# Up projection with stationary weights: the order of 512- and 256-column matmuls inside a slab

## The chip, the cores and the metric

One core of a Trainium2 chip. The metric is the device time of one execution in microseconds (us), the median of three runs for the kernel before. The trace is of one more execution, taken by the hardware profiler.

## The reference

A decoder trunk of two layers, 256 tokens, model width 2048, all in float32. Each layer has a token mixer, a cross attention into 256 memory tokens and a gated MLP, each between two RMS norms. The part that matters here is the MLP:

```python
def conv_ffn(h, w_up, conv_w, conv_b, w_down):
    S = h.shape[1]
    u = h @ w_up                      # (256 x 2048) @ (2048 x 11264)
    up = jnp.pad(u, ((0, 0), (CONV_WIDTH - 1, 0), (0, 0)))
    u = conv_b + conv_w[0] * up[:, 0:S] + conv_w[1] * up[:, 1:S + 1] + conv_w[2] * up[:, 2:S + 2]
    g, val = u[..., :D_FF], u[..., D_FF:]
    return (jax.nn.silu(g) * val).astype(h.dtype) @ w_down
```

## The kernel before, in words

**Precision.** TensorE works on float32 data in the type fp32r. To keep the accuracy, each operand is split in a high part (hi, rounded) and a low part (lo = value - hi). A product is the sum of three: hi x hi, lo x hi and hi x lo.

**Slabs.** All weights stream through a ring of four slots. A slab is 256 rows (two contraction tiles of 128, `SLAB_KT = 2`) by 512 columns, 512 KB. SyncE (SP) issues its DMA into `raw` once the slot is free (L332), ScalarE (ACT) writes `w_hi` (L435), VectorE (DVE) writes `w_lo` (L858), both two slabs ahead (`AHEAD`), and TensorE (PE) waits for `lo_ready` at the head of the slab and adds 1 to `slab_used` with its last matmul. The order of work on every engine is written out by hand, slab by slab.

**Two ways to multiply.** In most projections (`half_slab`, L1415 to L1424) the activations are stationary and the weights move: per contraction tile and half of the tokens three matmuls of 512 columns, at L1421, L1422 and L1423. The down projection is of this kind, with `hid_hi` and `hid_lo` as activations.

In the up projection a *group* is 8 slabs: 512 output columns over the whole contraction of 16 tiles. The first group of a layer is of the kind above. The other 21 groups of each layer (of 22) are *turned* (`slab_turned`, L1434 to L1450): the weights are stationary, four blocks of 128 columns each (f = 0 to 3), and the activations move. The result comes out transposed, each block in a PSUM bank of its own. The tile `a_hl` holds, for each contraction tile, the hi part of 256 tokens and next to it the lo part, so one matmul of 512 columns with `w_hi` computes hi x hi into the left half of the bank and hi x lo into the right half (L1443 for the first contraction tile, which clears the bank, L1447 for the others). One matmul of 256 columns with `w_lo` and the hi part adds lo x hi to the right half (L1444). So each contraction tile takes four matmuls of each kind, and a slab eight of each. ACT and DVE add the two halves once the group is done.

The two groups of a pair use different banks: `acc[:, 0]` and the two banks of `tp`, or `acc[:, 1]` and the two of `aux` (`u_banks`). Before a group PE waits until the banks have been read from the group before the last (`u_free`). `up_pair` runs two groups. During the up projection ACT and DVE also evacuate the banks (L780 and the lines around L1260), apply the three-tap convolution (L794, L1278, L1286), SiLU (L802) and the split of the product (L806, L1303).

**Other places named later.** In layer 1 the forget gate's projection (L1589 to L1591) runs matmuls of 256 columns that move `a_hl`, over stationary tiles of 16 columns. Transposes of 128 x 128 go through L1455.

The order of the three matmul statements in `slab_turned`:

```python
if kt == 0:
    pe.matmul(bank, w_hi[:, slot, j, cols], both, start=True, stop=False)
last = pe.matmul(bank[:, SEQ:2 * SEQ], w_lo[:, slot, j, cols], a_hi[:, kt, :], ...)
if kt:
    last = pe.matmul(bank, w_hi[:, slot, j, cols], both, ...)
```

Of the kernel before, what the change touches and what calls it, by code (L numbers as in the profile page):

```python
# [37 lines left out]
P = 128  # L38
D = 2048
SEQ = 256  # L40
HALF = 2
KT = D // P
# [7 lines left out]
SLAB_KT = 2  # L50
# [35 lines left out]
def build(nc, x, mem, positions, w_in_ab, w_out_ab, w_in_c, b_f, w_out_c,  # L86
# [5 lines left out]
    with ctx:  # L92
# [6 lines left out]
        def place(name, shape, dtype=F32, at=None):  # L99
            size = 4 * int(np.prod(shape[1:]))  # L100
            offset = cursor[0] if at is None else at
            if at is None:
                cursor[0] += (size + 31) // 32 * 32
                assert cursor[0] <= base + ARENA, (name, cursor[0] - base, ARENA)
            return nc.alloc_sbuf_tensor_at(name, shape, dtype, offset=offset)
# [3 lines left out]
        w_hi = place("w_hi", [P, RING, SLAB_KT, N], F32R)  # L109
        w_lo = place("w_lo", [P, RING, SLAB_KT, N], F32R)  # L110

        a_at = cursor[0]
        a_hl = place("a_hl", [P, KT, 2, SEQ], F32R)
        a_hi, a_lo = a_hl[:, :, 0, :], a_hl[:, :, 1, :]
# [116 lines left out]
        def stat(row, a, b):  # L231
            return stats[:, row, a:b]
# [72 lines left out]
        def u_banks(par):  # L305

            side = (tp, aux)[par]
            return (acc[:, par, 0, :], acc[:, par, 1, :], side[:, 0, :], side[:, 1, :])
# [10 lines left out]
        def m_out(h):  # L319

            return (tp if h < 2 else aux)[:, h % 2, 0:SEQ]
# [1089 lines left out]
        def _(pe):  # L1411
            def half_slab(h, slot, par, k0, kts, hi, lo, ready=None):


                rows = slice(h * P, (h + 1) * P)  # L1415
                o = acc[:, par, h, :]
                for j in range(SLAB_KT):
                    kt = k0 + j
                    if ready:
                        pe.wait_ge(ready[0], ready[1] + j)  # L1420
                    pe.matmul(o, hi[:, kt, rows], w_hi[:, slot, j, :], start=(kt == 0), stop=False)  # L1421
                    pe.matmul(o, hi[:, kt, rows], w_lo[:, slot, j, :], start=False, stop=False)  # L1422
                    last = pe.matmul(o, lo[:, kt, rows], w_hi[:, slot, j, :], start=False, stop=(kt == kts - 1))  # L1423
                return last  # L1424
# [8 lines left out]
            def slab_turned(n, slot, par, k0):  # L1433


                pe.wait_ge(lo_ready, n + 1)
                for j in range(SLAB_KT):
                    kt = k0 + j
                    for f, bank in enumerate(u_banks(par)):
                        cols = slice(f * P, (f + 1) * P)  # L1440
                        both = a_hl[:, kt].rearrange("p a b -> p (a b)")
                        if kt == 0:
                            pe.matmul(bank, w_hi[:, slot, j, cols], both, start=True, stop=False)  # L1443
                        last = pe.matmul(bank[:, SEQ:2 * SEQ], w_lo[:, slot, j, cols], a_hi[:, kt, :],  # L1444
                                         start=False, stop=False)
                        if kt:
                            last = pe.matmul(bank, w_hi[:, slot, j, cols], both,  # L1447
                                             start=False, stop=(kt == KT - 1))
                last.then_inc(slab_used, 1)

            def transposes(dst, src, tiles, done):
# [83 lines left out]
            for L in range(LAYERS):  # L1535
# [39 lines left out]
                for vg in range(4):  # L1575
# [5 lines left out]
                    for s in range(GS):  # L1581
                        if s == 3 and vg == 0:
                            qk_turn(7, 1)
                        if L and vg == 1 and s == 4:
# [8 lines left out]
                            for h in range(HALF):  # L1593
                                last = pe.matmul(aux[0:HEADS, 1, h * P:(h + 1) * P],
                                                 stat(1, h, h + 1).to_broadcast([P, HEADS]), ident[:],
                                                 start=True, stop=True)
# [85 lines left out]
                for g in range(D_GROUPS):  # L1682
                    y_free(mix, g)
                    for s in range(GS):
                        if g == 0:
# [11 lines left out]
                            if s == 5:  # L1697

                                pe.wait_ge(*LV(L, "tables_landed", 96))
                                for t in range(CW + 1):  # L1700
                                    last = pe.transpose(tp[:, 0, t * FF_TILES:(t + 1) * FF_TILES], conv_in[:, t, :],
                                                        ident[0:FF_TILES, 0:FF_TILES])
# [46 lines left out]
                for h in range(HALF):  # L1749
                    for s in (GS - 2, GS - 1):  # L1750
# [5 lines left out]
                        last = half_slab(h, s % RING, 1, SLAB_KT * s, KT, m_hi, m_lo)  # L1756
# [5 lines left out]
                for b in range(HALF):  # L1762
                    pe.wait_ge(*LV(L, ("m_ev_a", "m_ev_d")[b], 3))
                    for h in range(MEM_HEADS):
                        pe.wait_ge(*LV(L, "mp_st", h + 1))
                        last = pe.matmul(m_out(h), mv_sb[:, b, h * P:(h + 1) * P], mprobT[:, h, b * SEQ:(b + 1) * SEQ],
                                         start=(b == 0), stop=(b == 1))
# [37 lines left out]
                def up_pair(i, n, first):  # L1805
                    for q in range(GS if first else 0, 2 * GS):
                        if q % GS == 0:
                            u_free(i * 2 + q // GS)
                        if first and q == GS + 1:
                            row_turn()  # L1810
                        if first and q == GS + 3:
                            u_turn()
                        slab_turned(n + q, q % RING, q // GS, SLAB_KT * (q % GS))
# [63 lines left out]
```

## Time and profile before

| | |
|---|---|
| runs | 2504.85, 2505.92, 2506.89 us; median 2505.92 |
| profiled execution | 2505.45 us, its span 2503.6 us |
| instructions in the span | 35035, of them 12502 matmuls and 12502 weight loads |
| PE, PE's weight loads | busy 99% and 84% |
| VectorE, ScalarE, GpSimd | busy 62%, 51%, 1% |
| TensorE's granted clock, mean | 0.999 |
| DMA | 462.04 MB, mean 185 GB/s |
| turned groups of the up projection | about 533 to 1008 us (layer 0), 1781 to 2256 us (layer 1) |

The span is the time from the first to the last instruction of the profiled execution; its own device time is 1.9 us longer. Weight loads (PEld) overlap with matmuls. The ends of matmuls are modelled, and each is recorded as lasting until its data has gone through the array, so consecutive matmuls overlap in the record; the step from start to start tells how fast the stream goes.

### The profile page before, as it was taken

The page shows a single profiled execution, that of the slowest core. Times are in us where ns is not written, and L with a number is a line of the kernel's source. Part 1 is how long each engine was busy: PE and PEld are TensorE (multiplying, and loading weights), DVE is VectorE, ACT ScalarE, POOL GpSimd, SP SyncE. Part 2 cuts the span into 40 slices and gives each one's busy share as a digit, 9 for nine tenths or more (in the row PEclk, how much of TensorE's full clock was granted, in tenths as well). Part 3 has the DMA queues.
Part 4 walks back from the last instruction along what each step waited for, and adds up shares of the span by engine and source line. Part 5 has one row for each costly group of instructions (what it writes and reads, how often), then busy time and mean ns, then how long its engine had stood idle before and what let it go on. Part 6 is the DMA issues. An engine that isn't in the chain of part 4 may idle for free.

```text
span 2503.6 us, 35035 instructions
## 1 busy us (share of the span) xinstructions
PE 2483.4 (99%) x12502; PEld 2094.7 (84%) x12502; DVE 1560.2 (62%) x2173; ACT 1276.0 (51%) x1845; POOL 34.1 (1%) x92
## 2 busy tenths in 40 slices
PE   8999999999999999999999999999999999999998
PEld 7888888888888888888888888888888888888887
DVE  5555665677767677544564446566777776775444
ACT  6444554665555555434454455556655555554443
POOL 0000000000000000000000000000000000000000
PEclk9999999999999999999999999999999999999999
DMA  7656455556556665666566564455566566656665
GB/s 238 191 183 198 159 159 177 174 170 194 180 182 189 188 181 184 214 198 198 181 203 187 176 194 138 163 173 177 172 183 197 174 190 185 192 178 213 193 189 168
DMA packets 243113, 462.04 MB, mean 185 GB/s; under 512 B 17032, under 2 KB 19016, under 8 KB 243016
## 3 DMA queue, kind: packets, MB, share of 16 engines
q1 hardware_dynamic: 237384, 450.27, 57.6%
q10 hardware_dynamic: 5632, 10.49, 1.3%
q8 instruction: 60, 0.98, 0.2%
q14 instruction: 37, 0.30, 0.0%
HBM read 458.60 MB, written 2.10 MB: 184 GB/s over the span
## 4 chain that ended last, share of the span: by engine, by line
PE 95%; DVE 2%; ACT 1%; DMA 1%; issue 0%; POOL 0%; DVEq 0%; SPq 0%; POOLq 0%; ACTq 0%
PE acc L1421 18%; PE acc L1423 18%; PE acc L1422 18%; PE acc L1447 12%; PE acc L1444 6%; PE aux L1447 6%; PE tp L1447 6%; PE aux L1444 3%; PE tp L1444 3%; DVE w_lo L858 1%; PE tp L1455 1%; PE tp L1630 1%; PE acc L1443 1%; PE acc L1655 1%; ACT w_hi L435 0%
## 5 line engine op out<-in xcount | busy, mean ns | idle before, releaser
L858 DVE TENSOR_TENSOR w_lo<-raw,w_hi 128x1024 fp32r<-128x1024 f32 x848 | 1022.7, 1222 | 699.2 <-ACT w_hi L435 697.8
L435 ACT ACTIVATE w_hi<-raw 128x1024 fp32r<-128x1024 f32 x848 | 869.0, 1054 | 440.7 <-PE acc L1423 370.6
L1421 PE MATMUL acc<-w_hi,a_hl 128*128 128x512 f32 x1216 | 484.2, 398 | 4.2 <-DVE a_hl L885 4.0
L1423 PE MATMUL acc<-w_hi,a_hl 128*128 128x512 f32 x1216 | 475.4, 391 | 0.0
L1422 PE MATMUL acc<-w_lo,a_hl 128*128 128x512 f32 x1216 | 474.5, 390 | 0.0
L1447 PE MATMUL acc<-a_hl,w_hi 128*128 128x512 f32 x1260 | 473.1, 398 | 0.0
L1444 PE MATMUL acc<-a_hl,w_lo 128*128 128x256 f32 x1344 | 377.6, 281 | 0.0
L1447 PEld LDWEIGHTS acc<-a_hl,w_hi 128*128 128x128 f32 x1260 | 236.7, 188 | 56.5
L1421 PE MATMUL acc<-w_hi,hid_hi 128*128 128x512 f32 x704 | 274.0, 389 | 0.0
L1423 PE MATMUL acc<-w_hi,hid_lo 128*128 128x512 f32 x704 | 273.9, 389 | 0.0
L1422 PE MATMUL acc<-w_lo,hid_hi 128*128 128x512 f32 x704 | 273.9, 389 | 0.0
L1421 PEld LDWEIGHTS acc<-w_hi,a_hl 128*128 128x128 f32 x1216 | 228.9, 188 | 51.2 <-DVE w_lo L858 5.8
L1423 PEld LDWEIGHTS acc<-w_hi,a_hl 128*128 128x128 f32 x1216 | 228.8, 188 | 49.1
L1422 PEld LDWEIGHTS acc<-w_lo,a_hl 128*128 128x128 f32 x1216 | 229.3, 189 | 44.4
L1444 PEld LDWEIGHTS acc<-a_hl,w_lo 128*128 128x128 f32 x1344 | 253.8, 189 | 3.9
L1447 PE MATMUL aux<-a_hl,w_hi 128*128 128x512 f32 x660 | 247.8, 398 | 0.0
L1447 PE MATMUL tp<-a_hl,w_hi 128*128 128x512 f32 x600 | 225.3, 398 | 0.0
L1444 PE MATMUL aux<-a_hl,w_lo 128*128 128x256 f32 x704 | 197.7, 281 | 0.0
L1444 PE MATMUL tp<-a_hl,w_lo 128*128 128x256 f32 x640 | 179.5, 280 | 0.0
L1422 PEld LDWEIGHTS acc<-w_lo,hid_hi 128*128 128x128 f32 x704 | 132.2, 188 | 27.5
L1423 PEld LDWEIGHTS acc<-w_hi,hid_lo 128*128 128x128 f32 x704 | 132.2, 188 | 27.4
L1421 PEld LDWEIGHTS acc<-w_hi,hid_hi 128*128 128x128 f32 x704 | 132.2, 188 | 27.2
(200 smaller groups left out, 2234.6 us busy)
## 6 DMA issues: line engine op xcount, KB each, us to landing
raw<-in_w_up SPq DMA_DIRECT2D x352, 512.0 KB, 3.9
raw<-in_w_down SPq DMA_DIRECT2D x176, 512.0 KB, 4.6
raw<-in_w_in_ab SPq DMA_DIRECT2D x96, 512.0 KB, 4.2
raw<-in_w_in_c SPq DMA_DIRECT2D x96, 512.0 KB, 4.4
raw<-in_w_out_ab SPq DMA_DIRECT2D x32, 512.0 KB, 4.7
raw<-in_w_out_c SPq DMA_DIRECT2D x32, 512.0 KB, 4.6
raw<-in_w_mk SPq DMA_DIRECT2D x16, 512.0 KB, 4.0
raw<-in_w_mq SPq DMA_DIRECT2D x16, 512.0 KB, 4.0
```

Source lines behind the costliest of these rows:

```text
L435: act.activation(w_hi[:, s], raw[:, s], ACT.Copy).then_inc(hi_ready, 1)
L858: dve.tensor_tensor(w_lo[:, s], raw[:, s], w_hi[:, s].bitcast(F32), ALU.subtract).then_inc(lo_ready, 1)
L1421: pe.matmul(o, hi[:, kt, rows], w_hi[:, slot, j, :], start=(kt == 0), stop=False)
L1422: pe.matmul(o, hi[:, kt, rows], w_lo[:, slot, j, :], start=False, stop=False)
L1423: last = pe.matmul(o, lo[:, kt, rows], w_hi[:, slot, j, :], start=False, stop=(kt == kts - 1))
L1443: pe.matmul(bank, w_hi[:, slot, j, cols], both, start=True, stop=False)
L1444: last = pe.matmul(bank[:, SEQ:2 * SEQ], w_lo[:, slot, j, cols], a_hi[:, kt, :], start=False, stop=False)
L1447: last = pe.matmul(bank, w_hi[:, slot, j, cols], both, start=False, stop=(kt == KT - 1))
L1455: last = pe.transpose(dst(j, h), src(j, h), ident[:])
L1630: last = pe.matmul(o, qkT[:, q, t * P:(t + 1) * P], qkT[:, k, 0:b - a], start=True, stop=(L == 0))
L1655: pe.matmul(o, v_sb[:, 0, cols], probT[:, h % 2, 0:SEQ], start=True, stop=False)
```

## The change

Inside a slab all eight matmuls with `w_hi` (512 columns) are issued first, over both contraction tiles and the four blocks, and then all eight with `w_lo` (256 columns). The bank is cleared by the first of them as before, and the last matmul of the slab, which signals `slab_used`, is now one of 256 columns. The separate statement for the first contraction tile goes away.

```diff
                 pe.wait_ge(lo_ready, n + 1)
                 for j in range(SLAB_KT):
                     kt = k0 + j
+                    both = a_hl[:, kt].rearrange("p a b -> p (a b)")
                     for f, bank in enumerate(u_banks(par)):
-                        cols = slice(f * P, (f + 1) * P)
-                        both = a_hl[:, kt].rearrange("p a b -> p (a b)")
-                        if kt == 0:
-                            pe.matmul(bank, w_hi[:, slot, j, cols], both, start=True, stop=False)
-                        last = pe.matmul(bank[:, SEQ:2 * SEQ], w_lo[:, slot, j, cols], a_hi[:, kt, :],
-                                         start=False, stop=False)
-                        if kt:
-                            last = pe.matmul(bank, w_hi[:, slot, j, cols], both,
-                                             start=False, stop=(kt == KT - 1))
+                        pe.matmul(bank, w_hi[:, slot, j, f * P:(f + 1) * P], both, start=(kt == 0), stop=False)
+                for j in range(SLAB_KT):
+                    kt = k0 + j
+                    for f, bank in enumerate(u_banks(par)):
+                        last = pe.matmul(bank[:, SEQ:2 * SEQ], w_lo[:, slot, j, f * P:(f + 1) * P], a_hi[:, kt, :],
+                                         start=False, stop=(kt == KT - 1))
                 last.then_inc(slab_used, 1)
```

## Rows read from the trace of the kernel before

**Rows 1.** The page, busy us, share of the span, instructions

```profile
PE 2483.4 (99%) x12502; PEld 2094.7 (84%) x12502; DVE 1560.2 (62%) x2173; ACT 1276.0 (51%) x1845; POOL 34.1 (1%) x92
```

**Rows 2.** Stretches by time; the first line names the columns

```profile
core 0: us, PE busy (x) PEld busy (x) DVE busy (x) ACT busy (x) POOL busy (x), PEclk, DMA share, GB/s
...
623.40:668.60 45.20, 45.20 (x258) 39.21 (x257) 32.20 (x40) 23.73 (x30) 0.00 (x0) 1.00 0.61 186
...
1030.00:1100.00 70.00, 70.00 (x310) 57.97 (x309) 32.45 (x29) 28.72 (x30) 0.00 (x0) 1.00 0.67 215
```

**Rows 3.** Waits, 540 to 1029 us: total us, times, longest

```profile
ACT u_val L780 <- PE aux L1447: 51.0, 11, 4.7
...
SPq L332 <- DVE w_lo L858: 384.2, 173, 6.2
```

**Rows 4.** Timeline of PE, heads of a group and of the second after it: start us, us, what

```profile
601.79 0.39 PE L1443 MATMUL acc<-a_hl,w_hi 128*128 128x512 f32 x1
...
647.00 0.39 PE L1443 MATMUL acc<-a_hl,w_hi 128*128 128x512 f32 x1
```

**Rows 5.** Timeline of PE, down projection, first and last of 28

```profile
1099.83 0.39 PE L1421 MATMUL acc<-w_hi,hid_hi 128*128 128x512 f32 x1
...
1105.95 0.39 PE L1421 MATMUL acc<-w_hi,hid_hi 128*128 128x512 f32 x1
```

**Rows 6.** The page, costliest groups: busy us, mean ns | idle before

```profile
L1447 PE MATMUL acc<-a_hl,w_hi 128*128 128x512 f32 x1260 | 473.1, 398 | 0.0
L1444 PE MATMUL acc<-a_hl,w_lo 128*128 128x256 f32 x1344 | 377.6, 281 | 0.0
...
L1421 PE MATMUL acc<-w_hi,hid_hi 128*128 128x512 f32 x704 | 274.0, 389 | 0.0
...
L1444 PEld LDWEIGHTS acc<-a_hl,w_lo 128*128 128x128 f32 x1344 | 253.8, 189 | 3.9
```

**Rows 7.** Timeline of PE, a group's head and its first tile border

```profile
691.98 0.40 PE L1447 MATMUL aux<-a_hl,w_hi 128*128 128x512 f32 x1
692.22 0.39 PE L1443 MATMUL acc<-a_hl,w_hi 128*128 128x512 f32 x1
692.45 0.28 PE L1444 MATMUL acc<-a_hl,w_lo 128*128 128x256 f32 x1
692.56 0.40 PE L1443 MATMUL acc<-a_hl,w_hi 128*128 128x512 f32 x1
...
693.50 0.28 PE L1444 MATMUL tp<-a_hl,w_lo 128*128 128x256 f32 x1
693.62 0.28 PE L1444 MATMUL acc<-a_hl,w_lo 128*128 128x256 f32 x1
693.74 0.40 PE L1447 MATMUL acc<-a_hl,w_hi 128*128 128x512 f32 x1
```

**Rows 8.** Timeline of PE, forget gate, first and 46th matmul

```profile
1468.10 0.28 PE L1589 MATMUL aux<-a_hl,wf_hi 128*16 128x256 f32 x1
...
1473.37 0.28 PE L1589 MATMUL aux<-a_hl,wf_hi 128*16 128x256 f32 x1
```

**Rows 9.** Timeline of the weight loads at the places of rows 7

```profile
691.99 0.19 PEld L1443 LDWEIGHTS acc<-a_hl,w_hi 128*128 128x128 f32 x1
...
693.51 0.19 PEld L1444 LDWEIGHTS acc<-a_hl,w_lo 128*128 128x128 f32 x1
693.62 0.19 PEld L1447 LDWEIGHTS acc<-a_hl,w_hi 128*128 128x128 f32 x1
693.74 0.19 PEld L1444 LDWEIGHTS acc<-a_hl,w_lo 128*128 128x128 f32 x1
```

**Rows 10.** One line's instructions, L1444 and L1590: ns min/median/max

```profile
L1444 PE MATMUL tp<-a_hl,w_lo x640: 274/281/284, 557.9 to 2233.5; 128*128 128x256 f32 x160
...
L1590 PEld LDWEIGHTS aux<-a_hl,wf_lo x16: 93/94/96, 1468.1 to 1473.4; 128*16 128x16 f32 x16
```

**Rows 11.** Timeline of PE, eight transposes merged: start, us from first to last

```profile
1441.76 1.03 PE L1455 MATMUL tp<-ident,qk_stage 128*128 128x128 f32 x8
```

## Prediction

> **What bounds the kernel now.** I read the page's busy times first: TensorE (PE) is busy for 2483.4 of 2503.6 us, with 12502 matmuls and as many weight loads; VectorE and ScalarE are at 62% and 51% [rows 1]. The reader should see that whatever shortens PE's stream shortens the kernel, and nothing else can. But "busy" here is no measure of speed: matmuls overlap, each lasts some 0.39 us while the next starts 0.23 us later. So all costs below are pitches, from the start of one matmul to the start of the next, and not durations.
>
> The stretches by time come second. In a steady pair of groups of the up projection (623.4 to 668.6) PE is busy 45.20 of 45.20 us, DVE 32.20, ACT 23.73, and the granted clock is 1.00, the 2.4 GHz level [rows 2]. The waits come third: in the up projection of layer 0 the list has no wait of PE at all; ACT waits for PE, and the DMA queue (SP) waits 384.2 us for slabs to be split by DVE, whose own order follows PE [rows 3]. Everything that feeds PE is ahead of it and held back by it.
>
> Then the pace. A group (8 slabs) starts with an L1443, found in the timeline at 601.79 and, two groups on, at 647.00 [rows 4]. That is 45.21 / 2 = 22.605 us a group, 2.826 us a slab, and, with 64 pairs of a 512- and a 256-column matmul in a group, **353.2 ns a pair**. The down projection runs 512-column matmuls alone: 27 of them from 1099.83 to 1105.95, **226.7 ns each** [rows 5]. The page gives the same difference in durations: 389 ns there, 398 ns for L1447 here [rows 6]. The durations are modelled, but they move with the pitches, so the 9 ns are in the pitch as well: 226.7 + 9 = 236 ns for a 512-column matmul in the alternating order, which leaves 353.2 - 236 = 117 ns for a 256-column one. The timeline agrees to its 10 ns (0.23 to 0.24 and 0.11 to 0.12) [rows 7].
>
> **The change, part by part.**
>
> What stays: per slab 8 matmuls of 512 columns and 8 of 256, the same 16 weight loads, the same operands, one wait at the head and one signal from the slab's last matmul. In slabs other than the first of a group the order was 256, 512, 256, 512, ...; now 8 of 512 run, then 8 of 256. No DMA and no instruction of ACT, DVE, POOL or SP is added or moved. Each layer has 22 groups, and all but the first go by this function: 42 groups, **336 slabs**. (L1444 into acc, half of its banks, has 1344 = 336 x 4 records [rows 6].)
>
> *The 512-column matmuls.* Seven of the eight now follow one of their own kind; the first follows a 256. Price of one that follows its own kind: 226.7 ns, by the down projection [rows 5]. There the moving operand is a weight tile and here it is the activation tile a_hl, so I looked for the same with a_hl: the one place is the group's head, where L1443 follows L1447. It starts at 692.22, lasts 0.39 and not 0.40, and the next starts 0.23 later [rows 7]; its twins at 601.79 and 647.00 last 0.39 too [rows 4]. For the first of the eight I keep an alternating value, at the low end of the 0.23 to 0.24 us seen: 233 ns. Sum: 233 + 7 x 226.7 = 1820 ns, against 8 x 236 = 1888 now. Bounds: all at 226.7 (1814) and all at 236 (1888).
>
> *The 256-column matmuls.* Runs of them have two near rows. At the border from the first to the second contraction tile of a group two L1444 stand in a row: starts 693.50, 693.62, 693.74, so 0.12 and 0.12 [rows 7]. And the forget gate's matmuls (L1589 to L1591) are a run of 256-column matmuls that also move a_hl, with smaller weights (16 columns): 45 steps from 1468.10 to 1473.37, 117.1 ns each [rows 8]. That equals the 117 of the alternating order. I take 8 x 117.1 = 937 ns, less 4 ns for the first, which follows a 512 after 512s as at 692.45, where the step is 0.11: 933 ns. Bounds: half the down projection's pitch, 8 x 113.3 = 906 ns, and, above, 8 x 120 = 960 if a long run with full weights settles at the upper of the two steps seen. (A bound much higher is the slower rival, below.)
>
> *Weight loads.* A load lasts 189 ns in the record [rows 6], longer than a 256-column pitch. In the alternating order a short matmul always has a long neighbour; in the new one eight loads must go at a 117 ns step. The rows say that they can: at the border just named three loads start at 693.51, 693.62 and 693.74 [rows 9], each 0.19 us long by record, overlapping, and no matmul is late. I cost this at nothing. The cover is PE's ability to have loads in flight together; without it I price it as the slower rival.
>
> *The wait at the head.* The load that carries the slab's wait stood behind a 512 and now stands behind a 256. At the group's head, where two waits stand (this one and that for free PSUM banks), the load of L1443 starts at 691.99, 0.01 us after the matmul before it (691.98), like every other load [rows 9]; a wait already met delays nothing. Taken as nothing. Upper bound: the load becomes exposed by 189 - 117 = 72 ns a slab, 336 x 72 ns = 24 us. Below: nothing to gain, as nothing is lost there now.
>
> *The other engines.* A slab 2.6% shorter asks DMA for 186 x 1.027 = 191 GB/s; 215 is served at 1030 to 1100 [rows 2]. DVE goes from 71% to 73% of the stretch. PSUM banks and slab slots come free at the same instruction, the last of the slab or group. Nothing. The halves' accumulators get their low-part addition later inside the slab, but nobody reads before the group's end.
>
> *Sum.* New slab 1820 + 933 = 2753 ns; old 2826; saved 73 ns. The first slab of a group has four pairs in the order 512, 256 already and is otherwise the same, so I use one number: 336 x 0.073 = **24.5 us**, 1.0%. The profiled execution took 2505.45 us (span 2503.6, the rest lies outside); the median of the runs is 2505.92, 0.5 above. From the median: 2505.9 - 24.5 = 2481.4, say 2481. Favourable bounds: 1814 + 906 = 2720, 106 ns saved, 35.6 us, 2470. Unfavourable bound of the 256s alone: 2780, 46 ns, 15.5 us, 2490.
>
> A rule that would have it otherwise: from the rows, the same 512-column matmul costs 227 or 236 ns according to its neighbours [rows 5 to 7]. The Trainium skill, "TensorE: Matmul & The Clock Gate", section "Back-to-back issue gap", gives the warm gap as the column count over 2.4 plus 2.5 ns, with nothing in it of the neighbour; as an estimate from that page a slab would take 8 x (215.8 + 109.2) = 2600 ns in either order, and the change would move nothing. By that rule; the trace has 2826, and does not agree.
>
> **The rivals.**
>
> *Partial gain.* The penalty does not come from alternating as such, but from some phase between moving and loading: the short run settles at 120 to 124 ns, or the first 512s of each run keep their 236. For it: the durations of L1444 spread from 274 to 284 inside one steady pattern, so the penalty has a rhythm that I cannot derive [rows 10]. Against: the forget gate's long run averages 117.1. With the 256s at 122 the slab is 1820 + 976 = 2796, 30 ns saved, 10 us: 2496. Between 2487 and 2500.
>
> *No change.* The 236 belongs to the moving operand, not to the order: moving a_hl costs 0.46 ns a column (236/512, 117.1/256 in both orders), moving a weight tile 0.443 (226.7/512). For it: exactly this ratio, and that the forget gate's run moves a_hl at 117.1 with no alternation at all. Against: the L1443 at each group's head moves a_hl and has the fast 0.39 and 0.23 [rows 4, 7]. Time: 2506. A gap by column count alone, as in the skill's section named above, would have the same effect.
>
> *Slower: the loads limit the short run.* If only a pair or so of loads can be in flight and a longer run falls back to one load after the other, the 256s go at up to the load's 189 ns: 8 x 189 + 1820 = 3332, 506 ns more a slab, 170 us, 2676. It decides from (2826 - 1820)/8 = 126 ns on; at 130 the kernel is 11 us slower. For it: no row shows more than two full-weight 256s in a row, and the forget gate's loads are of 16 columns and last 94 ns [rows 10]. Against: three overlapping loads at a 0.12 step [rows 9], and the transposes, each with its own 128-column load, keep up too: eight take 1.03 us, and with 0.27 for the last that is 0.76 / 7 = 0.109 a step [rows 11].
>
> **How the numbers follow.** Full gain 0.62 (2481, from 2470 to 2490 by the bounds). Partial gain 0.15 (2490 to 2500). No change 0.13 (2506). Slower 0.10. What a measurement of this kernel can tell from no change is about 0.2%, 5 us, 15 ns a slab; all of full and partial lie beyond it. So faster 0.77, same 0.13, slower 0.10. The two gaining cases hold 0.77, so a range of 8 in 10 must reach into "no change": from 2469 to 2507, which leaves the slower case out.
>
> **What would show it.** Right: in the down projection nothing moves; in the up projection the groups start 22.02 us apart; the 512s' mean duration falls from 398 to about 390 and that of the 256s stays at 281; loads inside the short run start 0.117 apart; PE waits for nobody. Wrong: 512s at 398 in the middle of their run (then it is a_hl that costs); 256s at 0.13 us or more from start to start (loads); a gap ahead of each slab's first matmul (the wait); PE idle with DVE's w_lo as releaser (supply).

## The result and the profile after

The changed kernel took 2496.4 us in the median (2494.73 to 2497.19, 6 runs), the kernel before 2506.09 (2504.85 to 2506.89, 6 runs) beside it: a ratio of 0.9961, 95% interval 0.995 to 0.9972. It is faster, by 9.7 us; 24.5 had been forecast.

The page after, first its span and busy times, then the costliest groups that answer to [rows 1] and [rows 6] (L1441 is now the line of the long matmuls, L1445 that of the short ones; busy us, mean ns | idle before):

```profile
span 2495.4 us, 35035 instructions
...
PE 2474.3 (99%) x12502; PEld 2097.6 (84%) x12502; DVE 1560.6 (63%) x2173; ACT 1278.3 (51%) x1845; POOL 32.9 (1%) x92
...
L1441 PE MATMUL acc<-a_hl,w_hi 128*128 128x512 f32 x1344 | 420.4, 394 | 0.0
L1421 PE MATMUL acc<-w_hi,hid_hi 128*128 128x512 f32 x704 | 274.1, 389 | 0.0
...
L1445 PE MATMUL acc<-a_hl,w_lo 128*128 128x256 f32 x1344 | 268.4, 282 | 0.0
```

The down projection (L1421 on hid_hi) is where it was. The long matmuls of the up projection fell from 398 to 394 ns in `acc`, and the short ones rose from 281 to 282. PE is idle before neither of them. The stretches of time, same columns as [rows 2]:

```profile
623.40:668.60 45.20, 45.20 (x260) 39.75 (x259) 32.22 (x40) 23.79 (x30) 0.00 (x0) 1.00 0.61 191
```

PE is busy throughout, the granted clock is 1.00 as before (2.4 GHz), DMA moves the 191 GB/s that had been worked out, and the list of waits in the up projection of layer 0 has none of PE, as before. So all that happened is a change of pace inside PE's stream. One slab in the timeline of PE (pairs of matmuls merged: start, us from the first's start to the second's end):

```profile
700.57 0.63 PE L1441 MATMUL acc<-a_hl,w_hi 128*128 128x512 f32 x2
701.04 0.62 PE L1441 MATMUL tp<-a_hl,w_hi 128*128 128x512 f32 x2
701.50 0.62 PE L1441 MATMUL acc<-a_hl,w_hi 128*128 128x512 f32 x2
701.96 0.61 PE L1441 MATMUL tp<-a_hl,w_hi 128*128 128x512 f32 x2
702.41 0.40 PE L1445 MATMUL acc<-a_hl,w_lo 128*128 128x256 f32 x2
702.64 0.40 PE L1445 MATMUL tp<-a_hl,w_lo 128*128 128x256 f32 x2
702.88 0.40 PE L1445 MATMUL acc<-a_hl,w_lo 128*128 128x256 f32 x2
703.12 0.40 PE L1445 MATMUL tp<-a_hl,w_lo 128*128 128x256 f32 x2
703.36 0.63 PE L1441 MATMUL acc<-a_hl,w_hi 128*128 128x512 f32 x2
```

A slab is 703.36 - 700.57 = 2.79 us. The long ones take 1.84 (1.82 forecast), the short ones 0.95 (0.933 forecast). Read pair by pair: the first three pairs of long ones take 0.47, 0.46 and 0.46, the last 0.45, and two short ones 0.23 once and then 0.24. Timeline rows are rounded to 10 ns, so from here on I also give steps from the trace's starts in whole ns, medians over the 336 slabs. A group has eight slabs, and their medians are the same to 1 ns whichever slab of the group one takes:

```
position in the slab   1    2    3    4    5    6    7    8    sum (means)
8 of 512 columns      233  236  228  233  231  227  227  227   1842
8 of 256 columns      113  119  120  120  120  120  120  120    953
```

Together 2794 ns on the mean against the 2826 of a steady group before, 31.6 ns less, and 336 x 0.0316 = 10.6 us. That is a little too much, because not every slab before took 2826. Summed over all 336 turned slabs, the steps come to 948.3 us before and 938.9 after: 9.5 us less, next to the 9.7 us measured.

The 1.1 us between the two sums is worth a look. In the kernel before, 19 of a layer's 21 turned groups take 22.61 us each, but the first takes 22.42 (the transposes that stand between its slabs not counted) and the second 22.20, in both layers and with the same order of matmuls. Timeline of PE before, in the second turned group, two long matmuls 36 pairs apart:

```profile
560.23 0.39 PE L1447 MATMUL acc<-a_hl,w_hi 128*128 128x512 f32 x1
...
572.71 0.39 PE L1447 MATMUL acc<-a_hl,w_hi 128*128 128x512 f32 x1
```

12.48 / 36 is 346.7 ns a pair, or 2773 ns a slab, where the steady groups behind it take 353.2 and 2826 [rows 4]. The first group's last four slabs, behind its transposes, go at 2773 ns too, and the pace of 2826 sets in at the head of the third group and stays. So the alternating order has two paces, and the faster one is below what the changed kernel reaches.

### The profile page after: what moved, and what is told of

Same layout as the page of the kernel before. It is cut to its first block, busy times and chain, and to the rows that moved or that the text cites. A ratio compares the mean times of both kernels' runs of the same rounds, so it can differ in the third digit from the quotient of the medians.

```text
span 2495.4 us, 35035 instructions
## 1 busy us (share of the span) xinstructions
PE 2474.3 (99%) x12502; PEld 2097.6 (84%) x12502; DVE 1560.6 (63%) x2173; ACT 1278.3 (51%) x1845; POOL 32.9 (1%) x92
## 4 chain that ended last, share of the span: by engine, by line
PE 95%; DVE 2%; ACT 1%; DMA 1%; issue 0%; POOL 0%; DVEq 0%; SPq 0%; POOLq 0%; ACTq 0%
PE acc L1421 18%; PE acc L1423 18%; PE acc L1422 18%; PE acc L1441 12%; PE aux L1441 6%; PE acc L1445 6%; PE tp L1441 6%; PE aux L1445 3%; PE tp L1445 3%; DVE w_lo L858 1%; PE tp L1453 1%; PE tp L1628 1%; PE acc L1653 1%; ACT w_hi L435 0%; DMA g_post<-in_g_mem_post 0%
## 5 line engine op out<-in xcount | busy, mean ns | idle before, releaser
L1421 PE MATMUL acc<-w_hi,a_hl 128*128 128x512 f32 x1216 | 484.2, 398 | 3.7 <-DVE a_hl L885 3.6
L1423 PE MATMUL acc<-w_hi,a_hl 128*128 128x512 f32 x1216 | 475.6, 391 | 0.0
L1441 PE MATMUL acc<-a_hl,w_hi 128*128 128x512 f32 x1344 | 420.4, 394 | 0.0
L1421 PE MATMUL acc<-w_hi,hid_hi 128*128 128x512 f32 x704 | 274.1, 389 | 0.0
L1423 PE MATMUL acc<-w_hi,hid_lo 128*128 128x512 f32 x704 | 273.9, 389 | 0.0
L1421 PEld LDWEIGHTS acc<-w_hi,a_hl 128*128 128x128 f32 x1216 | 228.9, 188 | 51.0 <-DVE w_lo L858 5.3
L1423 PEld LDWEIGHTS acc<-w_hi,a_hl 128*128 128x128 f32 x1216 | 228.8, 188 | 49.0
L1445 PE MATMUL acc<-a_hl,w_lo 128*128 128x256 f32 x1344 | 268.4, 282 | 0.0
L1441 PEld LDWEIGHTS acc<-a_hl,w_hi 128*128 128x128 f32 x1344 | 231.2, 190 | 28.9
L1445 PEld LDWEIGHTS acc<-a_hl,w_lo 128*128 128x128 f32 x1344 | 231.0, 190 | 26.2
L1441 PE MATMUL aux<-a_hl,w_hi 128*128 128x512 f32 x704 | 218.1, 391 | 0.0
L1441 PE MATMUL tp<-a_hl,w_hi 128*128 128x512 f32 x640 | 198.2, 390 | 0.0
L1441 PEld LDWEIGHTS aux<-a_hl,w_hi 128*128 128x128 f32 x704 | 132.2, 188 | 30.2
L1423 PEld LDWEIGHTS acc<-w_hi,hid_lo 128*128 128x128 f32 x704 | 132.2, 188 | 27.4
L1421 PEld LDWEIGHTS acc<-w_hi,hid_hi 128*128 128x128 f32 x704 | 132.2, 188 | 27.2
L1441 PEld LDWEIGHTS tp<-a_hl,w_hi 128*128 128x128 f32 x640 | 120.2, 188 | 27.5
```

The lines of the kernel that those rows point to most:

```text
L1441: pe.matmul(bank, w_hi[:, slot, j, f * P:(f + 1) * P], both, start=(kt == 0), stop=False)
L1445: last = pe.matmul(bank[:, SEQ:2 * SEQ], w_lo[:, slot, j, f * P:(f + 1) * P], a_hi[:, kt, :], start=False, stop=(kt == KT - 1))
```

## The experiments

Beside each set of runs the kernel before was timed again; its medians lay between 2505.5 and 2506.2 us. The code cuts are shortened: `...` stands for what is left as it was.

**Does the moving operand cost, or the mix of widths?** All 16 matmuls 512 columns wide; what is computed in addition is lo x lo:

```diff
-last = pe.matmul(bank[:, SEQ:2 * SEQ], w_lo[...], a_hi[:, kt, :], ...)
+last = pe.matmul(bank, w_lo[...], a_hl[:, kt].rearrange("p a b -> p (a b)"), ...)
```

> The low-part matmuls are 512 columns wide as well (they add lo x lo, which the reference has and the kernel before leaves out), so the run is uniform in width while weights, banks and moving operand stay those of the up projection. If the width's change is what costs: 16 x 226.7 = 3627 ns a slab from the first to the last, about 336 x (3.627 - 2.826) = 269 us more, 2775 us. If moving a_hl costs 236 a matmul whatever the neighbours (the 'no change' rival of the prediction): 3776 ns, 2825 us.

Measured: 2779.63 us (a single run). Timeline of PE, the end of one slab, now also of 512 columns, and the first half of the next:

```profile
701.36 0.61 PE L1445 MATMUL acc<-a_hl,w_lo 128*128 128x512 f32 x2
701.82 0.62 PE L1445 MATMUL tp<-a_hl,w_lo 128*128 128x512 f32 x2
702.27 0.62 PE L1441 MATMUL acc<-a_hl,w_hi 128*128 128x512 f32 x2
702.72 0.61 PE L1441 MATMUL tp<-a_hl,w_hi 128*128 128x512 f32 x2
703.18 0.62 PE L1441 MATMUL acc<-a_hl,w_hi 128*128 128x512 f32 x2
703.63 0.62 PE L1441 MATMUL tp<-a_hl,w_hi 128*128 128x512 f32 x2
```

Each pair takes 0.45 to 0.46 us. In whole ns the median step is 227 in every position of the slab, the mean 226.7 (227.7 at the head), and the slab takes 3628 ns. The same `a_hl`, the same weights and banks run at the down projection's pace once the width is uniform. The rival "no change" (the 236 belongs to `a_hl`) is refuted.

**What does a uniform run of 256 columns cost?** Each long matmul is cut in two of 256, but for the first contraction tile of a group:

```diff
-pe.matmul(bank, w_hi[...], both, start=(kt == 0), stop=False)
+for b in range(2):
+    pe.matmul(bank[:, b * SEQ:(b + 1) * SEQ], w_hi[...], a_hl[:, kt, b, :], start=False, stop=False)
```

> Each long matmul is cut in two of 256 columns (with the same weights loaded twice), but for the first contraction tile of a group. A slab is then 24 matmuls of 256 columns with nothing to settle from. If a uniform run of 256 with full loads steps at 120.0 ns whatever came before, as inside the changed kernel's short run: 24 x 120 = 2880 ns, about 336 x (2.880 - 2.826) = 18 us more than before, some 2524 us. By the forget gate's step of 117.1 (the prediction's term): 2810 ns, 5 us less than before, 2501 us. If 113.3, half the down projection's step, were to be had: 2720 ns, 2470 us.

Measured: 2522.12 us (a single run). Timeline of PE, 4 and 2 merged:

```profile
700.24 0.64 PE L1445 MATMUL acc<-a_hl,w_hi 128*128 128x256 f32 x4
700.72 0.64 PE L1445 MATMUL tp<-a_hl,w_hi 128*128 128x256 f32 x4
701.20 0.64 PE L1445 MATMUL acc<-a_hl,w_hi 128*128 128x256 f32 x4
701.68 0.64 PE L1445 MATMUL tp<-a_hl,w_hi 128*128 128x256 f32 x4
702.16 0.40 PE L1450 MATMUL acc<-a_hl,w_lo 128*128 128x256 f32 x2
```

From 700.24 to 702.16 there are 16 steps: 120.0 ns each. So 120 is the price of a 256-column matmul with 128 columns of weights among its own kind, and neither the forget gate's 117.1 nor half of 226.7. (In cycles of 2.4 GHz the two uniform prices are 544 = 512 + 32 and 288 = 256 + 32. Their sum, 226.7 + 120.0 = 346.7 ns, is also the faster of the two paces of the alternating order.)

**Is 120 ns the time of a weight load?** The short matmuls made narrower or wider, in the changed order:

```diff
-last = pe.matmul(bank[:, SEQ:2 * SEQ], w_lo[...], a_hi[:, kt, :], ...)
+last = pe.matmul(bank[:, SEQ:SEQ + 224], w_lo[...], a_hi[:, kt, 0:224], ...)   # 224; 192 likewise
+last = pe.matmul(bank[:, SEQ - 32:2 * SEQ], w_lo[...], both[:, 0:288], ...)    # 288
```

> The changed order, with the low-part matmuls 224 columns wide instead of 256 (the last 32 tokens get no lo x hi term). Theory 'load limit': 120 ns is what a weight load of 128 columns takes, so the step inside the short run stays at 120 ns, slab 2793 ns or a little more, about 2496 us. Theory 'fixed price': a matmul in a uniform run costs (columns + 32) / 2.4 ns, which gives 226.7 for 512 and 120.0 for 256; the step falls to 106.7, slab 2793 - 8 x 13.3 = 2687 ns, 2461 us. Theory 'rate' (0.443 ns a column plus 6.7 ns): 105.9, about the same as the fixed price.

> The changed order, with the low-part matmuls 288 columns wide (32 columns too many, which go into the left half of the bank and falsify it). Theory 'load limit': the stream of 288 columns takes 288 x 0.4427 = 127.5 ns, longer than a 120 ns load, so the step is 127.5 and the long matmuls behind the run lose their penalty too (226.7 from the first one): slab 8 x 127.5 + 8 x 226.7 = 2834 ns. Theory 'fixed price': 133.3 a step, and the long ones keep 233, 236, 228, 233, 231: slab 2793 + 8 x 13.3 = 2900 ns. Times: about 2510 against 2532 us.

> The changed order with the low-part matmuls 192 columns wide (the last 64 tokens get no lo x hi term). At 224 columns the short run stepped at 112.2 ns on the mean, between the 106.7 of a fixed price per matmul and the 120 of a load limit. If 112 is what a load of 128 columns takes, the step at 192 columns stays at 112 (within 2 ns). If the price is columns plus 32 to 45 cycles, it falls to 93 to 99 ns.

Measured (a single run each): 224 columns 2475.82 us, 192 columns 2472.85, 288 columns 2533.39. The short run of one slab at 192 columns, timeline of PE, then of its weight loads (two merged):

```profile
703.36 0.36 PE L1445 MATMUL acc<-a_hl,w_lo 128*128 128x192 f32 x2
703.56 0.39 PE L1445 MATMUL tp<-a_hl,w_lo 128*128 128x192 f32 x2
703.78 0.39 PE L1445 MATMUL acc<-a_hl,w_lo 128*128 128x192 f32 x2
704.01 0.38 PE L1445 MATMUL tp<-a_hl,w_lo 128*128 128x192 f32 x2
704.23 0.65 PE L1441 MATMUL acc<-a_hl,w_hi 128*128 128x512 f32 x2
```

```profile
703.47 0.30 PEld L1445 LDWEIGHTS tp<-a_hl,w_lo 128*128 128x128 f32 x2
703.69 0.30 PEld L1445 LDWEIGHTS acc<-a_hl,w_lo 128*128 128x128 f32 x2
703.91 0.30 PEld L1445 LDWEIGHTS tp<-a_hl,w_lo 128*128 128x128 f32 x2
704.14 0.30 PEld L1441 LDWEIGHTS acc<-a_hl,w_hi 128*128 128x128 f32 x2
```

From the second short matmul on (it starts at 703.36 + 0.086, the first one's step in whole ns) the step is (704.23 - 703.446) / 7 = 112 ns, and the loads go from 703.47 to 704.14 in 6 steps of 112. At 224 columns, a sixth more work, it is 112 as well (mean of the last seven). So there is a floor at 112 ns that the width of the moving operand no longer moves, though one load lasts 0.19 us in the record (0.30 for two that overlap). That the weight loads set this floor is likely but not shown, since no run changed their width. It is no floor for every load of 128 columns: in the kernel before, transposes that move 88 columns load 128 columns of weights each, and three of those loads take 0.29 us in all, with a step of 75 to 80 ns from one matmul to the next:

```profile
351.09 0.29 PEld L1701 LDWEIGHTS tp<-ident,conv_in 88*128 88x128 f32 x3
```

The Trainium skill, "TensorE: Matmul & The Clock Gate", section "LDWEIGHTS (loading the stationary operand)", puts a load at its column count over 1.2, an estimate of 107 ns here; the trace's step of 112 is near it, that of 75 to 80 behind L1701 lies below it, and the recorded duration of 188 to 192 is not the load's share of the stream.

So 256 columns at 120 stand above this floor. 288 columns stepped at 131.4 ns on the mean, nearer to the fixed price of 133.3 than to the 127.5 of a load limit at 120. Their slab took 2904 ns where the fixed price had 2900, but that is in part luck: the short ones took 1051 ns and not 1059, and the long ones behind them 1853 and not 1842, as they did not settle at 227 (means of 230 to 234 in the eight positions). "Load limit at 120" fails on both sides, and the fixed price fails below 256 columns and is about 2 ns too high at 288.

**Does the slowness behind the short run depend on what is multiplied?** The changed kernel's own trace tells. Where the up projection ends, it goes from its short run straight to the down projection, with other operands, lines and banks. Timeline of PE there, and 2.8 us later:

```profile
1004.80 0.40 PE L1445 MATMUL aux<-a_hl,w_lo 128*128 128x256 f32 x2
1005.04 0.40 PE L1421 MATMUL acc<-w_hi,hid_hi 128*128 128x512 f32 x1
1005.28 0.40 PE L1422 MATMUL acc<-w_lo,hid_hi 128*128 128x512 f32 x1
1005.51 0.39 PE L1423 MATMUL acc<-w_hi,hid_lo 128*128 128x512 f32 x1
1005.74 0.40 PE L1421 MATMUL acc<-w_hi,hid_hi 128*128 128x512 f32 x1
1005.97 0.39 PE L1422 MATMUL acc<-w_lo,hid_hi 128*128 128x512 f32 x1
1006.21 0.39 PE L1423 MATMUL acc<-w_hi,hid_lo 128*128 128x512 f32 x1
...
1007.79 0.39 PE L1421 MATMUL acc<-w_hi,hid_hi 128*128 128x512 f32 x1
...
1008.47 0.39 PE L1421 MATMUL acc<-w_hi,hid_hi 128*128 128x512 f32 x1
```

Five steps from 1005.04 take 1.17 us (5 x 226.7 = 1.13); three from 1007.79 take 0.68. In whole ns the steps are 233, 236, 228, 233, 231, 226, 227: the sequence of the up projection's slabs to 1 ns, and in layer 1 to 1 ns again. It is the history of PE's own stream that sets it, not the operands. The kernel before says the same with its two paces: one order and the same tiles, at 2773 or 2826 ns a slab.

**Is it the number of switches?** Runs of four, two and three in place of eight, all with the same 16 matmuls:

```diff
+for r in range(0, 8, 4):                         # runs of 4; or of 2; or (0, 3), (3, 6), (6, 8)
+    for j, f in order[r:r + 4]: pe.matmul(... w_hi ..., 512 columns)
+    for j, f in order[r:r + 4]: last = pe.matmul(... w_lo ..., 256 columns)
```

> Runs of four: 4 matmuls of 512 columns, then 4 of 256, twice a slab. Theory 'switch': what costs is the change from short to long matmuls; after it the next five 512-column matmuls step at 233, 236, 228, 233, 231 ns instead of 226.7, and a run of 256-column ones steps at 113 once and then at 120. Then a slab has 4 x 2 long ones at 233, 236, 228, 233 and 2 x (113 + 119 + 120 + 120): 1860 + 944 = 2804 ns, which is 22 ns under the order before: 336 x 0.022 = 7.5 us, about 2498.6 us, 2 us slower than the changed kernel. Rival 'alternation only' (any order but the strict alternation gives the same pace): 2793 ns as in the changed kernel, 2496.4 us.

> Runs of two: 2 matmuls of 512 columns, then 2 of 256, four times a slab. Theory 'switch': 4 x (233 + 236 + 113 + 119) = 2804 ns a slab, as with runs of four, about 2498.6 us. If every switch costs the same whatever the run's length (a fixed price a switch, from 2826 ns with eight and 2793 with one: 4.7 ns each), 2807 ns and 2499.6 us. Rival 'alternation only': 2793 ns, 2496.4 us.

> Runs of three, three and two in each slab (3 long, 3 short, 3 long, 3 short, 2 long, 2 short). Runs of two took 2788 ns a slab, of four 2807, of eight 2794, so the number of switches does not set the time. Theory 'settling' by the steps seen behind a switch (233, 236, 228 long; 113 to 117, 119, 118 short): 2 x (697 + 351) + 233 + 231 + 113 + 119 = 2792 ns, 2495 us. If instead the price goes by the number of switches of the runs measured there is no value that fits all three; I then expect anything from 2788 to 2807, and only learn that it cannot be told beforehand.

Measured, with the step of a turned slab in the profile:

```
run length    slab ns   median us                          ratio to before (95%)
1 (before)      2826    2505.5 to 2506.2   (2773 ns in the second turned group of a layer)
2               2788    2494.23, again 2494.35, 2494.54     0.9952 (0.9935 to 0.9969)
3, 3, 2         2798    2497.35                             0.9967 (0.9955 to 0.998)
4               2807    2501.27                             0.9981 (0.9972 to 0.9991)
8 (changed)     2794    2496.4, again 2496.03               0.9961 (0.995 to 0.9972)
```

For each the slab's step accounts for the time, but it does not fall with the number of switches. My expectation for runs of two (2804 ns, 2 us slower than the changed kernel) missed, those for four (2804) and three (2792) were 3 and 6 ns off. In runs of two the short ones step at 113, 119, 116 and 113, that is, they never get as far as 120, and the long ones at 233, 231, 233, 236. In a third profile of this order layer 1 runs the same cycle half a turn later, with the same matmuls on the same banks, at the same 2787 ns: once more it is not the place in the slab that sets a step. In runs of four the second four short ones step at 118, 120, 120, 120 and the long ones before them at 235, 233, 236, 224. The timeline of PE in runs of two, half a slab:

```profile
699.99 0.63 PE L1441 MATMUL acc<-a_hl,w_hi 128*128 128x512 f32 x2
700.46 0.40 PE L1445 MATMUL acc<-a_hl,w_lo 128*128 128x256 f32 x2
700.69 0.63 PE L1441 MATMUL tp<-a_hl,w_hi 128*128 128x512 f32 x2
701.16 0.39 PE L1445 MATMUL tp<-a_hl,w_lo 128*128 128x256 f32 x2
701.39 0.62 PE L1441 MATMUL acc<-a_hl,w_hi 128*128 128x512 f32 x2
```

Two and two take 0.70 us each time, 1.40 the half slab, and 2788 ns the slab.

**One switch in two slabs.** 16 long ones over two slabs, then 16 short ones:

```diff
+pe.wait_ge(lo_ready, n + 2)        # both slabs split before the first matmul
+for m, j, f in order: pe.matmul(... w_hi[:, slot + m, ...], 512 columns)
+for m, j, f in order: last = pe.matmul(... w_lo[:, slot + m, ...], 256 columns)
+                      # the first slab's signal after its eighth short one
```

> Runs of sixteen: two slabs at a time (after the first pair of groups' odd one, which keeps the changed order), 16 matmuls of 512 columns over both slabs, then 16 of 256. Theory 'settling': after a run of short matmuls the long ones need five steps (233, 236, 228, 233, 231 ns, together 27 ns over 5 x 226.7) before they lock at 226.7, and the short ones step 113, 119 and then lock at 120. Two slabs then take 16 x 226.7 + 27 + 113 + 119 + 14 x 120 = 5566 ns, 2783 a slab, against 2794 in the changed kernel: 3.5 us less over the 320 slabs that go by pairs, about 2492.9 us. Rival 'mixed': what costs is how much of both kinds a slab holds, not the order: 2794 again, 2496.4 us.

Measured: 2577.9 us (2577.71 to 2578.48), ratio 1.0286 (1.0272 to 1.03): slower by 72 us. The expectation overlooked supply. The page's row of the long ones, and three waits between 600 and 1029 us (total, times, longest):

```profile
L1456 PE MATMUL acc<-a_hl,w_hi 128*128 128x512 f32 x1280 | 405.9, 398 | 62.2 <-DVE w_lo L858 61.6
```

```profile
ACT w_hi L435 <- PE aux L1460: 38.9, 17, 3.2
ACT w_hi L435 <- PE tp L1460: 34.4, 27, 1.7
...
PE acc L1456 <- DVE w_lo L858: 27.1, 35, 1.4
```

PE waits for DVE's split at the pairs' heads: the step from a pair's last matmul to the next head is 588 ns on the mean instead of 120, 160 x 0.47 = 75 us (160 pairs of slabs). Why is argued and not shown by a run: both slots of the next pair come free only as the pair before this one ends, and ACT and DVE have the two splits and the convolution to do, in order, while one pair runs. The waits agree with it. ACT's split waited for a short matmul of PE to free its slot for 73 us in this stretch, against 12 us from 540 to 1022 us in the changed kernel. Inside the run the steps were as expected (236, 229, 233, 231, then 227; 113, 119, then 120), and the run of short ones stayed at 120 for 13 steps in a row, so the steady values hold, but the order gives no time.

**Which is the best order?** Beside each other on one chip:

> The changed kernel itself, beside the order in runs of two on one chip, to tell the two apart: 2794.2 ns a slab against 2787.7, 336 x 6.5 ns = 2.2 us. Expected about 2496.4 us for this one.

> Runs of two beside the changed kernel: expected 2.2 us below it, about 2494.2 us. If the two come out equal, the 6.5 ns a slab of the profile are given back somewhere outside the slabs.

> The order in runs of two once more, beside the runs of sixteen on the same chip. Its slab took 2787.7 ns in the profile, 38 ns under the order before: 336 x 0.038 = 12.8 us, about 2493.3 us. If a run of sixteen really takes 2783 a slab, that one is 1 us faster than this; too near to be told apart by time, but not by the step of the slabs in the profile.

Measured: the changed kernel 2496.03 us (2495.89 to 2497.28), runs of two 2494.54 (2493.72 to 2495.27), against 2505.54 before; a set earlier, runs of two took 2494.35. The two sets of five runs do not overlap, and 1.5 us stand against 2.2 from the slabs' steps (2794.2 and 2787.6 ns). Runs of two are the fastest order tried. None of them came down to the 2773 ns a slab that the alternating order has in each layer's second turned group; no run tried to hold that pace.

## Why the prediction was right or wrong, point by point

- **What bounds the kernel:** right. PE had no gap in the up projection before and has none after. The count of 336 slabs, the unmoved down projection, supply and the wait at the head costing nothing: all as predicted.
- **The long matmuls, "233 + 7 x 226.7 = 1820 ns":** mis-sized, 1842 measured. The end value was right, and so was 233 for the first; that the second would have the end value at once was wrong. The first five need 28 ns more among them than at 226.7. The step leaned on one matmul at each group's head [rows 4, 7], which follows an alternating stretch; behind a run of eight short ones the state is another. Cost: 21.8 ns x 336 = 7.3 us. The prediction's own bound for this term, 1888, did not enter its unfavourable case, which moved the short ones alone.
- **The short matmuls, "8 x 117.1 = 937 ns, less 4":** mis-sized, 953 measured. I took the forget gate's step as the price of any run of 256 columns, although its loads are of 16 columns. With full loads a run locks at 120.0 ns, the value that I had only as upper bound from the 0.12 steps of [rows 7]. Cost: 19.6 ns x 336 = 6.6 us.
- **The slab before, "2826":** right in the pair of groups it was read from, and too high for the first two turned groups of each layer. Cost: 1.1 us. The three misses leave 24.5 - 7.3 - 6.6 - 1.1 = 9.5 us, which is what the two traces differ by over the turned slabs, and next to the 9.7 us measured.
- **The idea behind it,** that alternating is what costs, was half right. Against the uniform prices (226.7 and 120.0), alternation in steady groups makes a long matmul 9 ns dearer, as predicted, but a short one 3 ns cheaper (117 against 120). So even runs without any loss at the switch would give 8 x 346.7 = 2773 ns, 53 ns and not 73 below 2826. And alternation as such need not cost anything: the second turned group of each layer alternates at just that 2773 from its second slab on.
- **The rival that came true** is the partial gain, and in both of its forms: the short run settles at 120, and the first five long ones keep over half of their excess (5.6 of 9.3 ns on the mean). 2496.4 is inside its stretch (2487 to 2500). That its sum gives 2496 to the microsecond is luck: its 1820 + 976 has the long ones 22 ns too low and the short ones 23 too high. It was given 0.15, too little: the spread of L1444's durations inside one pattern [rows 10] was a sign that the price depends on history, and I set it aside for a mean.
- **No change** (the operand): refuted by the uniform run at 226.7. The Trainium skill's gap by column count alone ("TensorE: Matmul & The Clock Gate", section "Back-to-back issue gap", N/2.4 + 2.5 ns for a single matmul taken by itself) is not what this stream does either: 16 matmuls of the same widths took 2788 to 2826 ns by their order, and an estimate from that formula is 2600.
- **Slower by the loads:** did not happen. There is a floor, most likely the loads', but at 112 ns and not 189, so it lies below 120 and does not bind at 256 columns. It does at 224 and 192.
- **Open:** what in PE makes a long matmul slow behind short ones. Shown are a state carried over several matmuls, its independence of the operands, and that in the changed kernel it repeats to 1 ns in each slab. Which part of the engine holds it, why the runs of four come out worse than both two and eight, and what moves the alternating order from 2773 to 2826 ns at the head of the third turned group, is not settled.

## What to carry to other kernels

When PE is the bound, read steps from start to start, position by position, and price a sequence of matmuls by a sequence of the same widths *and* the same loads; a run that differs in one of them gives an estimate, not a price. Even the same sequence can have two paces, so read it in more than one place. In a mix of widths the order alone was worth 1.3% of the slab here (2826 to 2788 ns) and did not come out by adding prices, so it pays to try several run lengths before settling for one. And lengthening a run across slabs needs the supply to be looked at first: here the order with waits at the pairs' heads took 82 us more than the changed kernel, whose order had gained 10.

## What the runs showed that I had not expected

- A stream of matmuls with 128-column fp32r weights locks at 226.7 ns for 512 moving columns and at 120.0 ns for 256. Behind eight short ones the long ones needed five matmuls to get there, and the short ones two. Five is no upper bound: in the trace of before ten matmuls of 512 columns behind four transposes (L1421 to L1423, from 1462.5 us) step at 315, 235, 233, 236, 224, 231, 236, 228, 232 and 231 ns before 227.
- Strict alternation of the two widths runs at 346.7 ns a pair, the sum of the two prices, or at 353.2, in one and the same kernel.
- Loads of 128 columns of fp32r can follow each other every 112 ns while each lasts 188 to 192 ns in the record; narrowing the moving side from 224 to 192 columns leaves the step at 112.
- Cutting 512-column matmuls in two costs 13.3 ns each (2 x 120.0 against 226.7).
